# A hybrid decoder layer: norm sums ahead of a pair's scores, bulk loads on other queues, another order on VectorE

## The diff under test

1. Attention: the norm sums (`norm_sums`) that fall into a pair are issued ahead of the pair's scores, not between its two value products, and take the score buffer before the pair's units do. ScalarE's logarithm of the sum is split from the exponential that follows it and is placed ahead of the pair's two exponentials.
2. Loads of x: the rows of stage 1 leave SyncE's stream (where they waited for the weights `ak`) and are issued on GpSimd's ahead of the weights `G`, with semaphores of their own; those of stages 2 to 7 are issued from ScalarE's stream behind the evictions of the transposed rows. On GpSimd all weight loads now wait for the third block of x. The norm gains `mnw` are loaded earlier.
3. VectorE's order in a stage: `sums_of_log(0)` before `values(1)`, `products(0)` before `sums_of_log(1)`, `products(2)` before `sums_of_log(3)`.

```diff
@@ sp_p
             for j in H4:
                 e.dma_start(out=xt[j][:], in_=x_v[0][:, j, :]).then_inc(s_xt[j], 16)
+            e.dma_start(out=mnw[:], in_=mnw_d).then_inc(s_mnw, 16)
             e.dma_start(out=tpi, in_=pos_d).then_inc(s_pos, 16)
             e.dma_start(out=RST[:], in_=cst_d[:, C_RST:C_RST + 512]).then_inc(s_rst, 16)
-            e.dma_start(out=mnw[:], in_=mnw_d).then_inc(s_mnw, 16)
...
-            e.wait_ge(s_W["ak"], 32)
-            for j in H4:
-                e.wait_ge(s_hn, j + 1)
-                e.dma_start(out=xt[j][:], in_=x_v[1][:, j, :]).then_inc(s_xt[j], 16)
...
-                def x_rows(j):
-                    if st + 2 < NST:
-                        e.wait_ge(s_hn, 4 * (st + 1) + j + 1)
-                        e.dma_start(out=xt[j][:], in_=x_v[st + 2][:, j, :]).then_inc(s_xt[j], 16)
...
@@ act_p, x_evict
                 e.activation(out=hnT[st % 2][:, :, j * 128:(j + 1) * 128], ...).then_inc(s_hnT, 1)
+                if 1 <= st and st + 1 < NST:
+                    e.wait_ge(s_hn, 4 * st + j + 1)
+                    e.dma_start(out=xt[j][:], in_=x_v[st + 1][:, j, :]).then_inc(s_xt[j], 16)
@@ dve_p
                 values(st, 0)
+                sums_of_log(st, 0)
                 values(st, 1)
-                sums_of_log(st, 0)
                 values(st, 2)
+                products(st, 0)
                 sums_of_log(st, 1)
                 values(st, 3)
-                products(st, 0)
                 sums_of_log(st, 2)
                 products(st, 1)
                 masked(st, 0)
+                products(st, 2)
                 sums_of_log(st, 3)
-                products(st, 2)
@@ pool_p
-            for n, k in enumerate(KINDS):
+            e.wait_ge(s_xt[2], 16)
+            for k in KINDS:
+                if k == "G":
+                    for j in H4:
+                        e.wait_ge(s_hn, j + 1)
+                        e.dma_start(out=xt[j][:], in_=x_v[1][:, j, :]).then_inc(s_x1[j], 16)
                 for m in range(2):
-                    if (n, m) == (0, 1):
-                        e.wait_ge(s_xt[1], 16)
-                    if n == 1 and m == 0:
-                        e.wait_ge(s_xt[3], 16)
                     e.dma_start(out=W[k][:, 4 * m:4 * m + 4, :], ...).then_inc(s_W[k], 16)
@@ attention, buffers (the same order in both streams)
         for step in range(0, NSTEP, 2):
+            for n in pair_sums_at(step, SUM_LAG):
+                ring_of_sum[n] = n_ring
+                ring_free[n_ring] = (s_LNRb, n + 1)
+                n_ring += 1
             for g in pair(step):
                 ring_of_unit[g] = n_ring
                 ring_free[n_ring] = (s_exp, g + 1)
-                n_ring += 1
-            for n in pair_sums_at(step, SUM_LAG):
-                ring_of_sum[n] = n_ring
-                ring_free[n_ring] = (s_LNRb, n + 1)
                 n_ring += 1
@@ pe_b
             for step in range(0, NSTEP, 2):
+                for n in pair_sums_at(step, SUM_LAG):
+                    norm_sums(n)
                 for g in pair(step):
                     scores(g)
                 for g in (step - LAG, step - LAG + 1):
                     if 0 <= g < NU and has_values(g):
                         values(g)
-                    if g == step - LAG:
-                        for n in pair_sums_at(step, SUM_LAG):
-                            norm_sums(n)
@@ act_b
             for step in range(0, NSTEP, 2):
+                for n in pair_sums_at(step, SUM_LAG):
+                    log_sum(n)
                 for g in pair(step):
                     unit(g)
                 for n in pair_sums_at(step, SUM_LAG):
                     rsqrt(n)
```

More of the change, by code:

```diff
@@ L245, in build @@
         s_xt = [sem(f"xt{j}") for j in H4]
+        s_x1 = [sem(f"x1_{j}") for j in H4]
         s_ss = sem("ss")
@@ L418, in sp_p @@
                     rotated_out(st)
[L419 to L433, removed]
+                for c in H4:
+                    recurrence_out(c)
+                for c in H4:
+                    gate_out(c)
                 if st == 0:
@@ L794, in x_square @@
                 n = 4 * st + j
-                e.wait_ge(s_xt[j], 16 * (st + 1))
+                if st == 1:
+                    e.wait_ge(s_x1[j], 16)
+                else:
+                    e.wait_ge(s_xt[j], 16 * max(st, 1))
                 if n:
@@ L1359, in squares, with log_sum @@
                 e.activation(out=SQY[:], in_=accF[n % 2][:, 1, :], func=AF.Square, scale=scx[:, 1:2]).then_inc(s_SQY, 1)
-            def rsqrt(n):
+            def log_sum(n):
                 e.wait_ge(s_pU, n + 1)
@@ L1365, in rsqrt @@
                 e.activation(out=LNRb[:], in_=psc[ring_of_sum[n] % 2][:, 0, :], func=AF.Ln, scale=1.0 / 64).then_inc(s_LNRb, 1)
+            def rsqrt(n):
                 e.wait_ge(s_LNRb, n + 1)
```

## The computation

```python
hn = _rmsnorm(x, mix_norm_w[layer])                  # x: (8, 4096, 1024), one batch element per core
proj = hn @ w_in[layer]                              # 1024 x 4096
aq, ak, av, ag, hq, hf, hi, hg = jnp.split(proj, split_at, axis=-1)
aq = _partial_rotary(...); ak = _partial_rotary(...)
attn = _longnet_mixture(bhse(aq), bhse(ak), bhse(av))       # windows (128,1) (512,4) (2048,16)
f = lb + (1.0 - lb) * jax.nn.sigmoid(hf)
rec = _hgrn2_chunked(silu(hq), 1.0 - f, hi, jnp.log(f))     # S_t = diag(f_t) S_{t-1} + k_t v_t^T
y_attn = _head_rmsnorm(attn, attn_out_norm_w[layer], ATTN_HEADS) * jax.nn.silu(ag)
y_hgrn = _head_rmsnorm(rec, hgrn_out_norm_w[layer], HGRN_HEADS) * jax.nn.silu(hg)
x = x + jnp.concatenate([y_attn, y_hgrn], axis=-1) @ w_out[layer]
return _rmsnorm(x, final_norm_w)
```

## The kernel as it stood

| | before |
|---|---|
| time, median of 3 runs | 1047.85 us (1047.84 to 1049.44) |
| the profiled execution: time, and span of its slowest core | 1046.57 us, 1045.0 us |
| busy TensorE (matmul), VectorE, ScalarE, GpSimd | 888.4, 612.5, 619.8, 426.9 us |
| TensorE busy in 60 to 80 us, granted clock | 5.51 of 20 us, 0.74 |
| TensorE busy in 100 to 570 us, granted clock | 439.74 of 470 us, 0.99 |
| TensorE and ScalarE busy in 600 to 830 us, granted clock | 186.21 and 177.71 of 230 us, 0.87 |
| DMA share (mean of 16 engines) in 10 to 60 us | 1.03 to 1.15 of full |

### Its profile

The page is one execution under the profiler, slowest core; times in us unless marked ns, Lnnn a source line. Parts: engine busy times, 40 slices in busy tenths (PEclk is TensorE's granted clock), DMA queues, the critical chain, the costliest instruction groups (busy, mean ns, idle before and its releaser), DMA issues.

```text
span 1045.0 us, 20353 instructions; the slowest of 8 cores (1033.9 to 1045.0 us)
## 1 busy us (share of the span) xinstructions
PE 888.4 (85%) x5792; PEld 469.7 (45%) x5792; DVE 612.5 (59%) x888; ACT 619.8 (59%) x992; POOL 426.9 (41%) x518
## 2 busy tenths in 40 slices
PE   0847989989999899898998877877789989598896
PEld 0323435445454454444544444544455655343342
DVE  3346455476564655655616348567479678565665
ACT  1425556556565674656645577777688888643443
POOL 3114245545346353561534645464364574400000
PEclk9988999999999999999999988887899999899998
DMA  9992533414224143242124475366485460368986
GB/s 186 162 184 74 135 63 104 112 41 157 46 80 131 44 129 75 69 139 46 67 66 107 146 177 137 88 182 145 119 219 147 102 176 22 97 213 297 309 285 260
DMA packets 126651, 139.56 MB, mean 134 GB/s; under 512 B 67152, under 2 KB 108752, under 8 KB 126032
## 3 DMA queue, kind: packets, MB, share of 16 engines
q1 hardware_dynamic: 111424, 126.33, 42.0%
q0 software_dynamic: 8448, 8.39, 5.8%
q10 hardware_dynamic: 6672, 3.54, 1.4%
HBM read 104.42 MB, written 42.21 MB: 140 GB/s over the span
## 4 chain that ended last, share of the span: by engine, by line
PE 53%; DMA 14%; DVE 12%; issue 10%; ACT 8%; SPq 1%; ACTq 1%; POOL 1%; DVEq 1%; POOLq 0%
PE pp L456 23%; PE pp L454 7%; PE pO L1320 6%; PE psc L1301 5%; DMA W_ak<-w_in 3%; ACT P L1348 3%; DVE CUM L847 3%; DMA zt<-x 3%; PE pc L1528 2%; DMA yhl<-yh_scr 2%; PE pc L1530 2%; DMA wso<-w_out 2%; DMA qk_scr<-qst 2%; DVE acc L1406 2%; DVE Mt L855 1%
## 5 line engine op out<-in xcount | busy, mean ns | idle before, releaser
L1348 ACT ACTIVATE P<-psc 128x1024 bf16<-128x1024 f32 (+2 forms) x128 | 114.8, 953 | 23.0 <-PE psc L1301 22.8
L1301 PE MATMUL psc<-qTb,kTb 64*128 64x128 bf16 (+1 forms) x936 | 110.6, 364 | 13.1 <-ACT P L1348 8.0
L1474 POOL TENSOR_SCALAR_AFFINE_SELECT P<-P 128x512 bf16<-128x512 bf16 x128 | 89.2, 699 | 75.6 <-ACT P L1348 75.6
L1320 PE MATMUL pO<-P,V 128*128 128x128 bf16 (+1 forms) x752 | 102.6, 309 | 9.1 <-POOL P L1476 9.0
L992 POOL TENSOR_TENSOR qdec<-QS,E 128x512 bf16<-128x512 f32 x32 | 47.0, 1470 | 139.1 <-ACT E L685 115.7
L984 POOL TENSOR_SCALAR stB<-stS,gt 128x128 bf16<-128x128 f32 x96 | 56.3, 602 | 90.6 <-DVE stS L901 90.6
L1320 PEld LDWEIGHTS pO<-P,V 128*128 128x128 bf16 x752 | 77.0, 128 | 35.0 <-issue 32.4
L839 DVE CAST Vt<-pp 128x512 bf16<-128x512 f32 x32 | 22.0, 687 | 111.3 <-PE pp L454 111.3
L1528 PE MATMUL pc<-WO,yT 128*128 128x512 bf16 x256 | 68.0, 389 | 15.1 <-DMA yhl<-yh_scr 10.4
L1000 POOL TENSOR_TENSOR yh<-Y,SG 128x512 bf16<-128x512 f32 x32 | 50.1, 1582 | 71.9 <-ACT SG L618 66.7
L1476 POOL TENSOR_SCALAR_AFFINE_SELECT P<-P 128x512 bf16<-128x512 bf16 x112 | 75.6, 675 | 0.0
(11 more groups left out here) (138 smaller groups left out, 1834.7 us busy)
## 6 DMA issues: line engine op xcount, KB each, us to landing
xt<-x SPq DMA_DIRECT2D x32, 512.0 KB, 5.6
zt<-x SPq DMA_DIRECT2D x32, 512.0 KB, 9.2
out<-zt SPq DMA_DIRECT2D x32, 512.0 KB, 4.7
V<-v_scr SPq DMA_DIRECT2D x14, 768.0 KB, 8.1
v_scr<-vst SPq DMA_DIRECT2D x32, 192.0 KB, 2.3
qk_scr<-qst SPq DMA_DIRECT2D x32, 128.0 KB, 1.8
qk_scr<-kst SPq DMA_DIRECT2D x32, 128.0 KB, 1.8
yh_scr<-yh SPq DMA_DIRECT2D x32, 128.0 KB, 2.4
```

Source lines behind the costliest of these rows:

```text
L1301: ins = e.matmul(out=t[:, hh, col:col + w], lhsT=kTb[s % 2][hp, ks], rhs=qTb[s % 2][hp, qs], start=True, stop=True)
L1320: ins = e.matmul(out=pO[G % 2][:, hh, oc], lhsT=vb[:, hh * 64:hh * 64 + 128], rhs=prob(gp)[:, hh, col:col + w], start=g in opens and n_ == ...
L1348: e.activation(out=cols_of(prob(g)[:], g), in_=cols_of(psc[ring_of_unit[g] % 2][:], g), func=AF.Exp, scale=0.125).then_inc(s_exp, 1)
L1474: ins = e.affine_select(out=same, in_=same, pattern=[[0, 2], [0, 2], [1, 128]], compare_op=ALU.is_ge, fill=0.0, base=0, channel_multiplier=-1)
```

## Timing with the edit

Run time went up by 2.2%.

The changed kernel took 1074.94 us (median of 4 runs, 1068.10 to 1125.56) against 1047.98 us; the ratio is 1.0225, 95% interval 1.019 to 1.026. It is slower; 1032 us and a range up to 1044 us had been forecast.

The account below looks back on a forecast made before the run. Limits: a store queued behind loads at the start, TensorE's waits for `kinv` in the stages, ScalarE's pace between the attention's pairs. 1047.85 - 11 (start) - 9 (`kinv`) + 1 (ScalarE's loads) + 3 (attention) = about 1032 us, range 1019 to 1044.

Parts of the forecast that it names:

- 0.2 us worse for each of 32 sums: Attention: ScalarE's hole before the logarithm, about 0.62 us, against 0.43 us saved; put at 3 us of loss in all.
- strongest way to the other side: Attention: TensorE held at 32 sums without scores, 0.8 us each (26 us); some 1055 us in all; chance of slower 0.08.
- 11 us would remain: Start: freeing stage 0's query store from the loads of x regains 13.16 us of TensorE, less some for a later weight.
- priced at 1 us: Stages: loads issued by ScalarE may cost 1 us back.
- The 9 us: Stages: VectorE's new order removes about half of TensorE's 21.3 us in 20 waits for `kinv`.
- the 0.43 us of this forecast: Attention: ScalarE's gap between logarithm and exponential, which the new order was to save at the norm sums.

## Looking back

### Why the prediction was wrong

**The cause of the measured outcome.** Each norm sum, moved in front of a pair's scores, made TensorE wait for ScalarE's squares with no scores in flight, and ScalarE then wait for the sum. With this part of the change alone the kernel took 1066.14 us, 1.018 times the kernel before; the changed kernel took 1.0225. With the part alone TensorE waited 34.9 us for the squares in 28 waits on the core that was looked at, ScalarE then waited 26.4 us for the sums (2.3 us before), and the attention took 316.1 us in place of 292.3 us. With the same order but each sum a pair later, TensorE's wait for the squares was 3.9 us and the time 0.9997 of before. With the same places but a sum that reads a constant and waits for no squares, the attention took 297.0 us. Two interventions on the same link, and both take most or all of the loss away. They don't divide it between the two waits, which are the two ends of one chain.

**The clock.** On the core that was looked at about 12 of the 28 us are not idle time but slower matmuls, and in the median core about 8 of 24: the granted clock in the attention fell from 0.87 to 0.80 when TensorE's idle time rose from 45.2 to 60.9 us (median core: 0.88 to 0.84). The two go together in these runs, but not in step: with the sum a pair later the idle time was 52.4 us, more than before, and the clock 0.89, so the total alone doesn't set it, and no run here separates how the gaps are spread. The Trainium skill, "TensorE: Matmul & The Clock Gate", section "What's actually happening", says that "the default state is throttled, and activity releases the throttle"; the lower clock in the stretch with the longest waits agrees with it, and the run with the sum a pair later shows that the amount of idle time doesn't give the clock.

**The attention: the step that failed.** The prediction followed ScalarE's chain. It found that ScalarE loses 0.62 us from the squares to the logarithm and saves 0.43 us between the logarithm and the exponential behind it, and wrote "0.2 us worse for each of 32 sums", of which it kept 3 us in all. The saving is what was not there: ScalarE had stood idle for 0.4 us at one of the 32 sums of the kernel before, so a gap seen once was credited 32 times, about 14 us. (Waits of the same exponential for VectorE, 3.1 us in 3, shrank to 0.4 us.) The loss was larger than seen: ScalarE's wait for the sum came to 26.4 us in 31 waits, 0.85 us each. The attention grew by 23.8 us, 0.74 us a sum and not 0.1. The prediction also left out TensorE's side: the wait for the squares comes before the two scores, and the second scores wait for the logarithm as well (10.1 us), so that nothing behind the sum made up for the gaps on ScalarE: its waits for the scores of `Pa` grew as well, from 11.6 to 16.6 us. The price that the prediction gave for its strongest way to the other side, 0.8 us for each of 32 sums, is close to the measured one; that way had, with all others to slower, a chance of 0.08. The lower clock was in neither sum.

**The start: right mechanism, given back later.** The prediction said that stage 0's store of the query, behind four loads of x on one queue, cost 13.16 us, of which 11 us would remain. The store's wait did fall from 16.96 to 5.0 us, and with the loads moved alone TensorE's wait behind it fell from 12.9 to 1.8 us (median core). The Trainium skill, "DMA: Bandwidth & Descriptors", section "Queues, rings and completion order", has each DMA engine take its queues in turns; the shorter wait of a store whose queue no longer holds the loads agrees. But the weights now wait for the third block of x, and TensorE waited for them, 5.4 us in the median core where it had not waited before. There was also a gain that the forecast didn't have: VectorE waited 3.6 us for x and not 8.6 us, and no longer 2.2 us for the norm gains (core 5), and the first projection began 5.6 us earlier. Which part of the change gave that, the earlier norm gains or the weights held back, was not tested. Together 7.4 us were left at the beginning of stage 1. Then the 24 issues in ScalarE's stream, priced at 1 us, took their part: TensorE's wait for the gates' evictions was 5.9 us with the loads alone against 1.4 us before on one core, and 2.9 to 7.2 us over the eight. By the start of the attention the median core was 1.6 us ahead with the loads alone. That the issues cause those waits follows from their place, ScalarE's entries between the evictions, and was not tested by itself.

**VectorE's order: right mechanism, no gain.** Of the 21 us of waits for `kinv` half was to go, and did (19.5 to 10.9 us on one core). The 9 us were not earned: V's second bank is now evicted behind a running sum, for which TensorE waits 4.1 us, and its clock was one to three hundredths lower on most cores, with 5.8 us more busy time over 485 us in the median core. Why the clock was lower with shorter waits for `kinv` stays open. With this order alone the kernel took 1.0027 times the kernel before (1.0002 to 1.0052). Removing a wait was taken as removing time, in a part where TensorE already ran at 1.00 of its clock.

**What stays open.** Loads and VectorE's order together measured 0.9968 and the attention part 1.018; multiplied that is 1.0147, and the whole change measured 1.0225, above it. The whole change was timed on another occasion, and its ratio rests on three runs. Whether the parts make each other worse was not settled.

### What to carry to other kernels

Before an operation is moved in front of others on an in-order engine, look up what it waits for and when that is ready in the trace: here the squares came from ScalarE only about a microsecond after TensorE reached the sum's new place, and everything behind the sum paid for it. Follow the new order on each engine that takes part, not only on the one that seems to set the pace. Before a gap seen at one place is multiplied by the number of places, take its total and count from the view of waits: the 0.43 us of this forecast stood at one sum of 32. If the operation must stand in front, give its input more distance first; one pair of work more turned a 1.8% loss into none.

### What the runs showed of the hardware

The granted clock was lower where short waits were added, and busy time hides what that costs. The attention's 2130 matmuls took 246.81 us of busy time at 0.87 of the clock in the kernel before, and 2132 took 259.12 us at 0.80 with the norm sums in front (core 1). The share of the stretch in which TensorE was busy went from 85% to 81%, which alone would not show that each matmul had become slower; the count beside the busy time does. A total of idle time doesn't give the clock either: 52.4 us in 294 us went with 0.89, 45.2 us in 292 us with 0.87.

An issue of a load took 0.33 us as ScalarE's queue entry, and 24 of them between evictions went with 4.5 us more waiting on TensorE (core 1) when only the loads were moved, where I had expected 1 us.
